# Attention groups scored during the query projection, square roots ahead of the exponentials, six unused products

### What does this kernel compute?

```python
h = rms_norm(x, norm_mix[1])
qkv = h @ w_qkv                                   # 1024 -> 1280
q, k = rms_norm(q, q_gain), rms_norm(k, k_gain)   # per head, 64 wide
scores = q @ k_band.T * 64 ** -0.5 - slope * dist # masked outside the band
m = max(scores.max(-1), sink)
p = exp(scores - m)
o = (p / (p.sum(-1) + exp(sink - m))) @ v_band
x = x + o @ w_o
x = x + relu(rms_norm(x, norm_mlp[1]) @ mlp_up[1]) ** 2 @ mlp_down[1]
```

### Which lines change?

The query units come in group order (`Q_ORDER`), and their raw values stay in `q`; the query gain is multiplied into the key's. The scores of a group are taken as soon as its queries are there: of group 0 in the list after the eighth unit, of the next two after the tenth, of the last one behind the first group's values. All share two banks. The two square roots read the summed squares directly, and both stand ahead of the first exponential on ScalarE. The copies of the residual by token move from VectorE to ScalarE. Every group has its own output bank and its own high and low part, so a `w_o` unit waits for its group alone. `keep_busy` adds six products of 512 columns whose result nothing reads, four ahead of the first transposes and two ahead of the second. `WO_EARLY` and the later `wo_pe` are gone.

```diff
-WO_EARLY = 4
 GROUP_ORDER = (0, 2, 1, 3)
+Q_ORDER = [2 * g + j for g in GROUP_ORDER for j in (0, 1)]
+S_BANKS = (5, 6)
+T_BANKS = ((2, 3), (4, 7), (5, 6), (1, 7))
+O_BANK = (1, 0, 4, 0)
...
             def token_sums(i):
                 t.wait_ge(q_sq, i + 1)
                 if i == 4:
-                    t.wait_ge(v_tok, 1)
-                nc.tensor.matmul(PS[:, (7, 5)[i // 4], 2 * i:2 * i + 2], QS[i % 2][:, :], blk[:, 0:P:RH], start=True, stop=True)\
+                    t.wait_ge(rq_rt, 1)
+                p = Q_ORDER[i]
+                nc.tensor.matmul(PS[:, 7, 2 * p:2 * p + 2], QS[i % 2][:, :], blk[:, 0:P:RH], start=True, stop=True)\
                     .then_inc(q_ss, 1)
...
-                if j == 2:
+                if j == 3:
                     t.wait_ge(n_ri, 2 * NORM["qkv"] + 2)
                     nc.tensor.matmul(PS[:, 6, L:L + 1], RIN[:, RH:L], ident[:, 0:1], start=True, stop=True)
                     t.wait_ge(k_sq, 1)
                     nc.tensor.matmul(PS[:, 6, 0:L], blk, QKS[:, :], start=True, stop=True).then_inc(k_ss, 1)
-                elif j == 3:
+                elif j == 4:
                     t.wait_ge(v_ok, 1)
                     nc.tensor.transpose(PS[:, 5, 0:P], VF[:, 0:P], ident)
                     nc.tensor.transpose(PS[0:RH, 5, P:2 * P], VF[:, P:L], ident).then_inc(v_tr, 1)
-                if j >= 4:
+                if 4 <= j <= 7:
                     token_sums(j - 4)
-                if j in (5, 8):
+                if j == 7:
+                    scores_pe(t, 0)
+                elif j in (5, 8):
                     x_by_token_pe(t, j // 8)
+            token_sums(4)
+            token_sums(5)
+            scores_pe(t, 1)
             token_sums(6)
             token_sums(7)
+            scores_pe(t, 2)
...
             def queries(i):
                 act.wait_ge(evicted, a0 + 2 + i + 1)
-                act.wait_ge(vec_ok, 1)
                 if i >= 2:
                     act.wait_ge(q_ss, i - 1)
-                nc.scalar.activation(QS[i % 2][:, :], QR[i % 3][:, :], ACT.Square).then_inc(q_sq, 1)
-                nc.scalar.activation(Q[:, i], QR[i % 3][:, :], ACT.Copy, scale=VT[:, V_QS:V_QS + 1]).then_inc(q_gained, 1)
+                nc.scalar.activation(QS[i % 2][:, :], Q[:, Q_ORDER[i]], ACT.Square).then_inc(q_sq, 1)
 
             def query_roots(b):
 
-                act.wait_ge(rq_sc, b + 1)
-                heads = slice(8 * b, 8 * b + 8)
-                nc.scalar.activation(RQ[:, heads], RQ[:, heads], ACT.Sqrt, bias=VT[:, V_EPS:V_EPS + 1], scale=1.0 / RH)\
+                act.wait_ge(q_ss, 4 * b + 4)
+                act.wait_ge(q_eps, 2)
+                nc.scalar.activation(by_batch(RQ[:, :], b), by_batch(PS[:, 7, 0:NQ], b), ACT.Sqrt, bias=RT[:, 0:1])\
                     .then_inc(rq_rt, 1)
 
             for j in range(10):
                 u, a = u0 + j, a0 + j
                 n = qkv_width(j)[1]
+                if j == 8:
+                    query_roots(0)
...
+                elif j == 6:
+                    x_by_token_act(act, 0)
                 if j >= 3:
                     queries(j - 3)
             queries(7)
-            query_roots(0)
             query_roots(1)
+            x_by_token_act(act, 1)
...
+            def queries(j):
+                evict(j, Q[:, Q_ORDER[j - 2]], None)
+
+            for j in range(8):
                 sp.upto(ahead(u0 + j))
                 if j == 0:
                     norm_inverse(dve, "qkv")
...
                 elif j == 1:
                     evict(1, VF[:, :], v_ok)
                 else:
-                    if j >= 5:
-                        dve.wait_ge(q_gained, j - 4)
-                    evict(j, QR[(j - 2) % 3][:, :], None)
-                if j == 4:
+                    queries(j)
+                if j == 2:
+                    nc.vector.tensor_scalar(NSNK[:, :], VT[:, V_SNK:V_SNK + NQ], -1.0, None, ALU.mult).then_inc(q_eps, 1)
+                elif j == 4:
                     dve.wait_ge(k_rt, 1)
                     dve_ch.step(nc.vector.reciprocal(QKR[:, :], QKR[:, :]))
                     dve_ch.wait()
                     for kv in two:
                         rows = half_rows(kv)
-                        m = nc.vector.scalar_tensor_tensor(K2[rows, kv], QK[rows, :], VT[rows, V_KG:V_KG + 1],
+                        m = nc.vector.scalar_tensor_tensor(K2[rows, kv], QK[rows, :], VT[rows, V_QS:V_QS + 1],
                                                            QKR[rows, :], ALU.mult, ALU.mult)
                     m.then_inc(k_norm, 1)
-                elif j == 7:
-                    x_by_token_dve(dve, 0)
-            x_by_token_dve(dve, 1)
-            for b in two:
-                query_squares(b)
-            for b in two:
-                query_norms(b)
+                    dve_ch.step(nc.vector.reciprocal(RT[:, :], PS[:, 6, L:L + 1]))
+                    dve_ch.wait()
+                    nc.vector.tensor_scalar(RT[:, :], RT[:, :], RT[:, 0:1], EPS * RH, ALU.mult, ALU.mult).then_inc(q_eps, 1)
+
+            query_norms_dve(dve, 0)
+            softmax_dve(dve, 0, lambda: queries(8))
+            queries(9)
+            softmax_dve(dve, 1, lambda: sp.upto(FIRST["wo"] + 1))
...
-            biases(range(12))
+            biases(range(4 * GROUP_ORDER[0], 4 * GROUP_ORDER[0] + 4))
             pool.wait_ge(k_norm, 1)
             for kv in two:
                 here, there = half_rows(kv), half_rows(1 - kv)
                 pool.dma_start(K2[there, kv], K2[here, kv]).then_inc(k2_in, 16)
-            biases(range(12, NQ))
+            for g in GROUP_ORDER[1:]:
+                biases(range(4 * g, 4 * g + 4))
...
+        def scores_pe(t, i):
+
+            g = GROUP_ORDER[i]
+            if i == 0:
+                t.wait_ge(k2_in, 32)
+                t.wait_ge(k_norm, 1)
+                t.wait_ge(q_eps, 2)
+                t.wait_ge(v_tok, 1)
+            else:
+                t.wait_ge(sc_read, i)
+            t.wait_ge(evicted, ACC["qkv"] + 2 * i + 4)
+            for j in two:
+                for par in two:
+                    rows = half_rows(par)
+                    m = nc.tensor.matmul(PS[:, S_BANKS[par], WIN * j:WIN * j + WIN], Q[rows, 2 * g + j],
+                                         K2[rows, g // 2], start=True, stop=True)
+            m.then_inc(sc_pe, 1)
...
                 t.wait_ge(p_norm, i + 1)
+                if i == 0:
+                    t.wait_ge(evicted, ACC["qkv"] + 9)
+                elif i == 1:
+                    t.wait_ge(x1_in, 2)
+                    t.wait_ge(rq_rt, 2)
+                elif i == 3:
+                    t.wait_ge(o_lo, 1)
                 for j in range(4):
-                    m = nc.tensor.transpose(bank(2 * i)[:, j], PP[:, 4 * g + j, 0:P], ident)
+                    m = nc.tensor.transpose(bank(T_BANKS[i][0])[:, j], PP[:, 4 * g + j, 0:P], ident)
                 m.then_inc(ta_pe, 1)
                 for j in range(4):
-                    m = nc.tensor.transpose(bank(2 * i + 1)[0:RH, j], PP[:, 4 * g + j, P:WIN], ident)
+                    m = nc.tensor.transpose(bank(T_BANKS[i][1])[0:RH, j], PP[:, 4 * g + j, P:WIN], ident)
                 m.then_inc(tb_pe, 1)
 
+            def keep_busy(bank_n, times):
+
+                for _ in range(times):
+                    nc.tensor.matmul(PS[:, bank_n, :], ident, CON[:, 0:HALF], start=True, stop=True)
+
+            t.wait_ge(evicted, ACC["qkv"] + 9)
+            keep_busy(T_BANKS[0][0], 4)
             probs_transposes(0)
+            values(0)
+            scores_pe(t, 3)
+            keep_busy(T_BANKS[0][1], 2)
             probs_transposes(1)
-            values(0)
+            wo_unit_pe(t, 0)
+            wo_unit_pe(t, 1)
             values(1)
-            t.wait_ge(o_lo, 1)
-            wo_unit_pe(t, 0)
             probs_transposes(2)
-            wo_unit_pe(t, 1)
+            wo_unit_pe(t, 2)
+            wo_unit_pe(t, 3)
+            values(2)
             probs_transposes(3)
-            values(2)
-            wo_unit_pe(t, 2)
+            wo_unit_pe(t, 4)
             values(3)
-            wo_unit_pe(t, 3)
-            t.wait_ge(o_lo, 2)
-
-        def attn_bank(b):
-
-            return (PS[:, b, :].rearrange("p (a j m) -> p a j m", a=2, j=2),
-                    [M2[:, :, part, 0:OWN].rearrange("p (a b j) m -> p b a j m", a=2, b=2)[:, b] for part in two])
+            wo_unit_pe(t, 5)
+            wo_unit_pe(t, 6)
+            x2_transposes_pe(t, 0)
+            wo_unit_pe(t, 7)
...
-            sp.upto(FIRST["wo"] + WO_EARLY - 1)
-            exponentials(0)
-            exponentials(1)
+            exponentials_act(act, 0)
+            exponentials_act(act, 1)
             probs_copies(0)
-            exponentials(2)
+            exponentials_act(act, 2)
+            attention_hi(0)
             probs_copies(1)
-            attention_hi(0)
-            exponentials(3)
+            sp.upto(FIRST["wo"] + 3)
+            exponentials_act(act, 3)
```

(197 more changed lines are left out.)

### Where does the old version spend its time?

One profiled execution on the slowest core, in us unless ns is written; L12 is line 12 of the kernel. 1 busy time (PEld: TensorE's weight loads), 2 busy tenths in 40 slices (PEclk: granted clock), 3 DMA queues, 4 the chain that ended last, 5 costly groups with the idle time before them and its releaser, 6 DMA issues.

```text
span 719.4 us, 23002 instructions; the slowest of 8 cores (706.8 to 719.4 us)
## 1 busy us (share of the span) xinstructions
PE 655.2 (91%) x9050; PEld 564.5 (78%) x9050; DVE 498.4 (69%) x814; ACT 402.6 (56%) x758; POOL 162.3 (23%) x187
## 2 busy tenths in 40 slices
PE   3998999899999979888978999999999858899998
PEld 2877877677778767777868999999999845687886
DVE  4585767676575756563454898886776882789996
ACT  5575535443534435431433687775555665788874
POOL 0220003244432123323130342220001811022100
PEclk9998999999999999999976999999999976999999
DMA  8723110221122221212162677777776961689990
GB/s 233 247 77 99 60 32 33 56 83 33 32 62 62 62 61 34 61 33 91 61 221 64 176 240 248 237 216 249 222 236 225 293 269 32 237 283 323 334 365 35
DMA packets 32521, 108.23 MB, mean 150 GB/s; under 512 B 3456, under 2 KB 5760, under 8 KB 32416
## 3 DMA queue, kind: packets, MB, share of 16 engines
q1 hardware_dynamic: 32352, 106.68, 46.7%
q0 software_dynamic: 64, 0.10, 0.0%
HBM read 106.14 MB, written 0.52 MB: 148 GB/s over the span
## 4 chain that ended last, share of the span: by engine, by line
PE 77%; DVE 10%; issue 6%; ACT 4%; DMA 2%; DVEq 0%; POOL 0%; ACTq 0%; SPq 0%; POOLq 0%
PE ps L432 14%; PE ps L2045 13%; PE ps L672 7%; PE ps L434 6%; PE ps L470 6%; PE ps L979 5%; PE ps L669 5%; PE ps L1042 2%; DVE w_lo L405 2%; DMA w_raw<-weights 2%; PE ps L448 2%; PE ps L1015 1%; PE ps L841 1%; PE ps L1007 1%; PE ps L1035 1%
## 5 line engine op out<-in xcount | busy, mean ns | idle before, releaser
L405 DVE TENSOR_TENSOR w_lo<-w_raw,w_hi 128x1024 fp32r<-128x1024 f32 x172 | 215.0, 1262 | 55.9 <-ACT w_hi L400 52.3
L400 ACT CAST w_hi<-w_raw 128x1024 fp32r<-128x1024 f32 x172 | 179.9, 1048 | 66.3 <-PE ps L434 21.8
L432 PE MATMUL ps<-h,w_hi 128*128 128x384 f32 (+1 forms) x296 | 83.7, 360 | 0.0
L434 PE MATMUL ps<-h,w_lo 128*128 128x192 f32 (+1 forms) x296 | 73.0, 247 | 0.0
L432 PE MATMUL ps<-hidden,w_hi 128*128 128x384 f32 x256 | 72.9, 359 | 0.0
L672 PE MATMUL ps<-own_x,w_own 128*128 128x196 f32 x272 | 61.9, 355 | 3.8 <-issue 3.5
L434 PE MATMUL ps<-hidden,w_lo 128*128 128x192 f32 x256 | 64.1, 250 | 0.0
L470 PE MATMUL ps<-h_first_half,w_hi 128*128 128x512 f32 x144 | 48.9, 423 | 12.0 <-DVE h_first_half L510 11.4
L434 PEld LDWEIGHTS ps<-h,w_lo 128*128 128x128 f32 x296 | 57.6, 195 | 0.0
L432 PEld LDWEIGHTS ps<-h,w_hi 128*128 128x128 f32 x296 | 56.6, 191 | 0.1
L672 PEld LDWEIGHTS ps<-own_x,w_own 128*128 128x128 f32 x272 | 44.8, 195 | 8.6 <-issue 6.3
(11 more groups left out here) (305 smaller groups left out, 1399.6 us busy)
## 6 DMA issues: line engine op xcount, KB each, us to landing
w_raw<-weights SPq DMA_DIRECT2D x172, 512.0 KB, 5.3
w_own<-weights SPq DMA_DIRECT2D x17, 512.0 KB, 3.7
x_first_half<-xw SPq DMA_DIRECT2D x4, 512.0 KB, 9.4
x_second_half<-xw SPq DMA_DIRECT2D x4, 512.0 KB, 12.5
own_x<-xw SPq DMA_DIRECT2D x2, 392.0 KB, 5.1
residual<-xw SPq DMA_DIRECT2D x1, 768.0 KB, 5.9
constants<-consts SPq DMA_DIRECT2D x1, 672.0 KB, 12.8
lora_w<-lora SPq DMA_DIRECT2D x1, 512.0 KB, 11.4
```

The source lines that it names most:

```text
L400: nc.scalar.copy(WH[slot][:, :], WR[raw][:, :]).then_inc(w_hi, 1)
L405: nc.vector.tensor_tensor(WL[slot][:, :], WR[raw][:, :], WH[slot][:, :].bitcast(F32), ALU.subtract).then_inc(w_lo, 1)
L432: nc.tensor.matmul(pair, WH[slot][:, w], both(k), start=first and k == 0, stop=False, skip_group_check=True)
L434: m = nc.tensor.matmul(acc_hi(a, n), WL[slot][:, w], both(k)[:, 0], start=False, stop=last and k == KD - 1, skip_group_check=True)
```

### What were the times without the change?

| what | value |
| --- | --- |
| time, median of 3 runs | 716.57 us (716.24 to 718.22) |
| the profiled execution's own time | 720.98 us |
| its span, slowest core (3) | 719.4 us |
| spans of the 8 cores | 706.8 to 719.4 us |
| TensorE matmul busy | 655.2 us (91%) |
| VectorE, ScalarE, GpSimd busy | 498.4, 402.6, 162.3 us |
| share of TensorE in the chain that ended last | 77% |
| granted clock, mean of the cores | 0.957 to 0.973 |

### What happened to the run time?

Slower: a run takes 1.0% more time than it did.

The changed kernel takes 723.73 us and the kernel before 716.50 us, each the median of 12 runs. The ratio is 1.0105, with a 95% interval of 1.0079 to 1.0130: about 7.5 us slower, outside the forecast range.

The account below looks back on a forecast made before the run. TensorE was taken to wait for the softmax, then work at half clock. Terms 2 + 1.5 - 1 - 1 + 2 gave 3.5 us less, so 713.0 us, range 709.5 to 717.5 us.

Parts of the forecast that it names:

- The key copy: First scores, now among the query units, wait for the copied keys while weights are loading: about 1 us lost.
- The square roots ahead of the exponentials: Softmax start: both roots precede the first exponential, so only ScalarE's 2.9 us wait before its table load is gainable; 2 us or less.
- the later sums of the second group: Softmax: the second group's inverse sums come behind the fourth scores, which gives back about 1 us.
- The unused products: Softmax waits: six products, about 4.3 us, mostly in idle time; if they hold the clock up, 2 us gained.
- Earlier output units: Attention output: each output product waits for its own group alone, ending the old 1.8 us wait; 1 to 2 us gained.
- The strongest way to the other side: Scores wait several microseconds for keys; unused products run at half clock, end late; second group late: about 719 us.

### Why was the prediction wrong?

The prediction was 713.0 us, faster, with a range of 709.5 to 717.5 us. The time was 723.73 us, 1.05% above the kernel before (interval 0.79% to 1.30%).

The main cause is the wait of TensorE for the key copy. The change takes the first scores between the eighth and the ninth of the ten units of the projection; they need the keys in the other half of the partitions, and the copy that brings them was still on its way. TensorE stood idle for 5.3 to 7.7 us on the eight cores, 6.2 us in the mean, and its granted clock fell to 0.50 in that time, so the next unit ran at 1.2 GHz. With the copy and its wait left out, and all else of the change kept, the kernel took 0.9954 of the time before (0.9919 to 0.9989), and the stage from the sums of squares to the last output product was 10.2 us shorter than in the changed kernel. The kernel before with nothing but this wait added took 1.0114 times as long (1.0048 to 1.0179).

Point by point:

- **The key copy, put at about 1 us: the step that failed.** The prediction saw that the first scores now wait for it while weights are loading, and mis-sized the term: it was 10.2 us in the stage, 6.2 us of them the wait itself. The prediction read the start of the issue and the 1.24 us of issuing, and not when the copy landed. The trace of the kernel before shows that for the same two copies on core 3:

```profile
DMA to landing us min/median/max: 5.8/6.2/6.6
```

They were issued at 571.50 and 572.2 us, and so the later landed at 578.0 us or after, while the eighth unit was done at about 573.4 us. That alone is about 5 us of waiting. It was the landing that had to be read, not the issue.
- **The clock behind a wait, not counted there.** The prediction gave the clock a gain of 2 us where the unused products stand and no loss where a new wait arises. Of the 10.2 us only 6.2 are the wait itself. The work right behind it accounts for 2.8 us more: from the start of the first scores to that of the second, with two query units in between, TensorE took 8.3 us instead of 5.5 us without the copy, in the mean of the cores. On core 4 two products of the first of these units followed each other after 0.43 us, and of the other after 0.23 us. About 1.2 us arise further on.
- **The other terms came near in sum, and in part by luck.** The square roots ahead of the exponentials, the earlier output units, the unused products and the later sums of the second group were together forecast at 4.5 us less. With the copy left out the stage was 3.5 us shorter than before (61.7 against 65.3 us), and the ratio of 0.9954 is 3.3 us. But this is a difference of larger parts: to the end of the last query unit the stage was 1.6 us shorter than before, from there to the first output product 5.4 us shorter, and from there to the last one 3.5 us longer, a loss that the prediction does not have. The 2 us for the two square roots ahead of the exponentials were not measured by themselves in any run.
- **The unused products, put at a gain of 2 us by the clock.** The gain was there: with them taken out the stage was 2.8 us longer, and four transposes took 1.08 us on a core where they had taken 0.60 us with them. The ratio of the whole time did not resolve this (1.0126 to the kernel before, interval 1.0076 to 1.0176), but the mean span of the eight cores did: 719.9 to 721.5 us in four runs without the products, 715.0 to 719.8 us in eleven with them. Their length was put too low, at about 4.3 us, worked out from score products that use 64 of the 128 rows: the six took 5.7 us on a core where the clock stayed at 1.00, and 7.4 us in the mean of the changed kernel's cores.
- **Earlier output units, put at 1.5 us.** The wait for the attention output fell from 1.8 to 0.5 us. But a wait of 2.9 us that the prediction did not name came up on every core: ScalarE makes the high part of the sixth output unit only after the last group's output, so the low part is late. With it made earlier the stage took 70.6 instead of 71.9 us, as 1.25 us of the wait passed to the attention output and 1.25 us to a later sum.
- **The strongest way to the other side** was named rightly in its first half, a wait of several microseconds for the key copy. It was given a price of 719 us, and slower a chance of 0.15. Its second half, that the unused products run at half clock and end too late, came on one core of eight. On the other seven the transposes of the first group, though part of the products ran at the low clock on four of these too, started 0.25 us after the probabilities were ready, as soon as without the products. On core 5 the first four products took about 6 us, most of it at a granted clock of 0.50, instead of 3.7 us at 1.00, and the transposes started 1.43 us after the probabilities, which were ready at 585.96 us:

```profile
584.49 1.47 POOL L1864 TENSOR_TENSOR probs<-probs,softmax_stats 128x768 f32<-128x768 f32 x1 [14.04 <-DVE softmax_stats L2005]
...
587.39 0.60 PE L1920 MATMUL ps<-constants,probs 128*128 128x128 f32 x4
```

The copy is slow because of the weight loads around it. With the loads of the fourth output unit and all behind it held until the copy had landed, it landed in 1.8 to 2.0 us instead of 6.0 to 8.6 us, TensorE no longer waited, and the stage took 63.2 us. The Trainium skill, page "DMA: Bandwidth & Descriptors", section "Anatomy of one DMA — SWDGE (gpsimd) path", gives a fit of about 2.0 us plus the bytes over 436 kB per microsecond for a transfer issued by GpSimd. For 48 KB that is an estimate of 2.1 us. The run with the loads held back agrees, with 1.8 to 2.0 us; the changed kernel, with 6.0 to 8.6 us while the weights were loading, does not, and there the measurement decides.

Left open: whether the changed kernel with the loads held back is faster than the kernel before, as its time was measured too few times (its stage of 63.2 us is 2.0 us shorter); what makes up the 1.2 us that the wait for the copy costs behind the query units; and why the clock falls ahead of the unused products on some cores and not on others.

### What carries over to other kernels?

When work is moved earlier on an engine that works in order, check the landing of every transfer that it needs, under the traffic of that moment, and not its issue: everything behind it waits too, also what was ready. A wait put into a dense stretch of products can cost more than its own length, as the clock falls with it: here 10.2 us for a wait of 6.2 us, and 7.5 us for one of 5.3 us. And small transfers that something waits for should not be issued behind a burst of prefetches; here holding ten loads back took 4 us or more off the copy, and the first of them, issued at 552.4 us on core 4, was not read before 596.9 us.

### What did the runs show of the hardware?

- Two copies of 48 KB from one half of the partitions to the other landed in 6.0 to 8.6 us behind a burst of weight loads, with the transfer engines of core 4 at a share of 0.91 to 1.02, and in 1.8 to 2.0 us when ten of the loads ahead of them were held back. Weight loads in the same stretch took 17.0 us in the median (core 4), so the copies did not wait for the whole queue of them.
- On core 4 a wait of 6.2 us brought the granted clock from 1.00 to 0.50, and it was still 0.50 from 572 to 574 us, after TensorE had been busy again from 570.38 us. With the copy left out the clock was 1.00 on core 5 in all the stretches shown, softmax waits included; on core 0 of the same execution it was 0.50 from 572 to 578 us, after a wait of 1.3 us at 571.49 us.
- The releaser that the profile names can be another one. VectorE's wait ahead of the first scores is put down to the biases of GpSimd:

```profile
548.61 4.09 POOL L1851 TENSOR_SCALAR probs<-constants 128x192 f32<-128x192 f32 x4 [0.30 <-POOL squares L1533]
...
572.58 1.39 DVE L2025 SCALAR_TENSOR_TENSOR probs<-ps,q_inverse_norms,probs 128x192 f32<-128x192 f32 x4 [6.34 <-POOL probs L1851]
```

The four biases that it needs were done at 552.70 us. What came last were the scores, at 572.0 us (570.38 us and 1.65 us), and so the same late key copy.
